# The w_out projection computed transposed, with the natural layout recovered through a scratch array

### What does this kernel compute?

```python
merged = sigmoid(gr + bg_r) * y_ret + sigmoid(gm + bg_m) * y_moba
x = x + merged @ w_out[layer]
h2 = rms_norm(x, norm2_g[layer])
x = x + jnp.square(jax.nn.relu(h2 @ w_up[layer])) @ w_down[layer]
...
return rms_norm(x, normf_g)
```

### What does the change do?

The w_out units are cut as 256 output channels by the full contraction and run transposed, the first two of them with tiles 0 to 5 of both ahead of tiles 6 and 7 of both. x^T is loaded as the residual, so the sum is x2^T directly. VectorE turns it in 32x32 blocks, four DMAs write the blocks to a scratch array in memory in runs of 128 bytes, and one DMA reads x2 back in natural layout.

```diff
-O_QK, O_NAT, O_GATE, O_RET, O_MOBA, O_OUT, O_UP = 0, 8, 13, 21, 25, 29, 31
+O_QK, O_NAT, O_GATE, O_RET, O_MOBA, O_OUT, O_UP = 0, 8, 13, 21, 25, 29, 33
...
-    units += [w_out[:, 4 * half:4 * half + 4, 512 * n:512 * n + 512] for half in range(2) for n in range(2)]
+    units += [w_out[:, :, 256 * n:256 * n + 256] for n in range(4)]
...
+    turned_to = turned.rearrange("(t j) (k a i) -> a j k t i", j=32, a=4, i=32)
...
             sp.wait_ge(rv_made, RET_HEADS)
-            sp.dma_start(nat_b[:, :, :], x_v).then_inc(x_again, 16)
+            sp.dma_start(x2_t.rearrange("p (q c) t -> p q (c t)", q=4), xt_v).then_inc(x_again, 16)
...
-            with sp.Fori(0, MLP_CHUNKS - 1) as c:
+            chunk(0)
+            chunk(1)
+            sp.wait_ge(blocks_made, 4)
+            for a in range(4):
+                sp.dma_start(turned_to[a], x2_blocks[32 * a:32 * a + 32, :, :].rearrange("p k (t i) -> p k t i", i=32)
+                             ).then_inc(blocks_out, 16)
+            chunk(2)
+            sp.wait_ge(blocks_out, 64)
+            sp.wait_ge(xt_lo, 2 * KD)
+            sp.dma_start(nat_b[:, :, :], turned_v).then_inc(x2_back, 16)
+            with sp.Fori(3, MLP_CHUNKS - 1) as c:
+                chunk(c)
...
             def x2_hi(n):
-                for k in range(4 * n, 4 * n + 4):
-                    act.wait_ge(xt_made, k + 1)
-                    nc.scalar.activation(act_b[:, k, 0, :], x_bank(k), ACT.Copy,
+                act.wait_ge(x2_made, n + 1)
+                for k in (2 * n, 2 * n + 1):
+                    nc.scalar.activation(act_b[:, k, 0, :], x2_t[:, k, :], ACT.Copy,
                                          scale=cols[:, 8 + k:9 + k]).then_inc(xt_hi, 1)
-            for u in range(U_OUT - 1, U_OUT + 3):
-                make_hi(*unit(u + AHEAD))
-            x2_hi(0)
-            x2_hi(1)
+            make_hi(*unit(U_OUT - 1 + AHEAD))
+            for n in range(4):
+                make_side(O_OUT + n)
+                if n < 3:
+                    make_hi(*unit(U_OUT + n + AHEAD))
+                x2_hi(n)
             make_hi(*unit(U_OUT + 3 + AHEAD))
...
             def residual(n):
...
-                output_wait(dve, o)
-                for t in range(2):
-                    part = nat_b[:, t, 512 * n:512 * n + 512]
-                    nc.vector.tensor_tensor(part, pair[o % 2][:, t, :], part, ALU.add).then_inc(x2_made, 1)
+                add_side(O_OUT + n, S_OUT + n, (O_OUT + n) % 2, branch[:, :, :])
+                dve.wait_ge(out_read, O_OUT + n + 1)
+                part = x2_t[:, 2 * n:2 * n + 2, :]
+                nc.vector.tensor_tensor(part, branch[:, :, :], part, ALU.add).then_inc(x2_made, 1)
...
+            def x2_turn(n):
+                dve.wait_ge(x2_made, n + 1)
+                nc.vector.transpose(x2_blocks[:, 2 * n:2 * n + 2, :].rearrange("p k t -> p (k t)"),
+                                    x2_t[:, 2 * n:2 * n + 2, :].rearrange("p k t -> p (k t)")).then_inc(blocks_made, 1)
-            for u in range(U_OUT - 1, U_OUT + 3):
-                make_lo(*unit(u + AHEAD))
-                if u == U_OUT + 1:
-                    residual(0)
-            x2_lo(0)
-            residual(1)
-            x2_lo(1)
+            make_lo(*unit(U_OUT - 1 + AHEAD))
+            for n in range(4):
+                residual(n)
+                if n < 3:
+                    make_lo(*unit(U_OUT + n + AHEAD))
+                x2_lo(n)
+                x2_turn(n)
             make_lo(*unit(U_OUT + 3 + AHEAD))
...
-            for u in range(U_OUT, U_MLP):
-                half, n = divmod(u - U_OUT, 2)
-                if half == 0:
-                    output_free(O_OUT + n)
-                pe.wait_ge(merged_lo, 2 * half + 2)
-                natural_unit(u, act_a, (O_OUT + n) % 2, half,
-                             between=(lambda: x2_turn(0)) if u == U_MLP - 1 else None)
+            for tiles in (range(0, 6), range(6, 8)):
+                for u in (U_OUT, U_OUT + 1):
+                    o = O_OUT + u - U_OUT
+                    if tiles[0] == 0:
+                        output_free(o)
+                        unit_ready(*unit(u))
+                    for n in range(2):
+                        ins = half_wide(u % SLOTS, act_a, o % 2, n, (merged_lo, 0, 2), tiles)
+                    if tiles[0]:
+                        ins.then_inc(units_used, 1)
+            for u in (U_OUT + 2, U_OUT + 3):
+                o = O_OUT + u - U_OUT
+                output_free(o)
+                wide_unit(*unit(u), act_a, o % 2)
...
                     if part == 0:
                         unit_ready(slot, rnd)
-                        pe.wait_ge(x2_made, 2 + 2 * half)
+                        output_free(O_UP + half)
...
-                    if part == 0 and half == 0:
-                        x2_turn(1)
```

More of the change, by code:

```diff
@@ L30 @@
 U_QK, U_NAT, U_GATE, U_RET, U_MOBA, U_OUT, U_MLP, U_END = 0, 8, 18, 26, 30, 32, 36, 68
-O_QK, O_NAT, O_GATE, O_RET, O_MOBA, O_OUT, O_UP = 0, 8, 13, 21, 25, 29, 31
-S_QK, S_GATE, S_RET, S_MOBA, S_UP = 0, 8, 16, 20, 24
+O_QK, O_NAT, O_GATE, O_RET, O_MOBA, O_OUT, O_UP = 0, 8, 13, 21, 25, 29, 33
+S_QK, S_GATE, S_RET, S_MOBA, S_OUT, S_UP = 0, 8, 16, 20, 24, 28
 MLP_CHUNKS = 8
@@ L100, in start_pieces, with hybrid_block @@
     return np.concatenate([xt, first.reshape(P, 4, QUARTER)], axis=2).transpose(1, 0, 2)
-def hybrid_block(nc, x, start, col_rows, weights, normf_g, consts, out):
+def hybrid_block(nc, x, start, col_rows, weights, normf_g, consts, turned, out):
     x_v = x[0].rearrange("(t p) d -> p t d", p=P)
     out_v = out[0].rearrange("(t p) d -> p t d", p=P)
+    xt_v = start.rearrange("q p c -> p q c")[:, :, 0:2 * T]
+    turned_v = turned.rearrange("(t p) d -> p t d", p=P)
+    turned_to = turned.rearrange("(t j) (k a i) -> a j k t i", j=32, a=4, i=32)
     with ExitStack() as ctx:
@@ L134, in hybrid_block @@
         ones = sb("ones", [P, P])
+        x2_t = nat_b[:, :, :].rearrange("p a b -> p (a b)").rearrange("p (k t) -> p k t", k=KD)
+        x2_blocks = nat_a[:, :, :].rearrange("p a b -> p (a b)").rearrange("p (k t) -> p k t", k=KD)
         rstd_row = sb("rstd_row", [P, T])
@@ L171, in hybrid_block @@
         x_again = sem("x_again")
+        blocks_made = sem("blocks_made")
+        blocks_out = sem("blocks_out")
+        x2_back = sem("x2_back")
         gf_loaded = sem("gf_loaded")
@@ L189, in hybrid_block @@
         row_made = sem("row_made")
-        xt_made = sem("xt_made")
         xt_hi = sem("xt_hi")
@@ L263, in output_wait @@
             else:
-                eng.wait_ge(units_used, U_OUT + 3 + o - O_OUT)
-        def x_bank(k):
-            return bank[k % 4][:, (k // 4) * T:(k // 4) * T + T]
+                eng.wait_ge(units_used, U_OUT + 1 + o - O_OUT)
         def x_first(k):
@@ L332, in _, with chunk @@
                 load(*unit(u))
-            with sp.Fori(0, MLP_CHUNKS - 1) as c:
+            def chunk(c):
                 load(UP_A[0], UP_A[1] + c)
@@ L538, in x2_squares @@
                 for t in range(2):
-                    act.wait_ge(x2_made, 2 * n + t + 1)
                     if n or t:
                         act.wait_ge(x2_sq, 2 * n + t)
+                    else:
+                        act.wait_ge(x2_back, 16)
                     nc.scalar.activation(junk[:, 0:512], nat_b[:, t, 512 * n:512 * n + 512], ACT.Square,
@@ L564, in up_side @@
                 act.wait_ge(units_used, used)
-                act.wait_ge(out_read, O_OUT + n)
+                act.wait_ge(out_read, O_UP + n)
                 nc.scalar.copy(side[:, :, :], pair[(O_UP + half) % 2][:, :, T:]).then_inc(side_made, 1)
@@ L862, in residual @@
             def residual(n):
-                o = O_OUT + n
                 if n == 0:
                     dve.wait_ge(x_again, 16)
-                output_wait(dve, o)
-                for t in range(2):
-                    part = nat_b[:, t, 512 * n:512 * n + 512]
-                    nc.vector.tensor_tensor(part, pair[o % 2][:, t, :], part, ALU.add).then_inc(x2_made, 1)
+                add_side(O_OUT + n, S_OUT + n, (O_OUT + n) % 2, branch[:, :, :])
+                dve.wait_ge(out_read, O_OUT + n + 1)
+                part = x2_t[:, 2 * n:2 * n + 2, :]
+                nc.vector.tensor_tensor(part, branch[:, :, :], part, ALU.add).then_inc(x2_made, 1)
             def x2_lo(n):
-                for k in range(4 * n, 4 * n + 4):
+                for k in (2 * n, 2 * n + 1):
                     dve.wait_ge(xt_hi, KD + k)
-                    nc.vector.scalar_tensor_tensor(out=act_b[:, k, 1, :],
-                                                   in0=x_bank(k),
+                    nc.vector.scalar_tensor_tensor(out=act_b[:, k, 1, :], in0=x2_t[:, k, :],
                                                    scalar=cols[:, 8 + k:9 + k], in1=act_b[:, k, 0, :].bitcast(F32),
                                                    op0=ALU.mult, op1=ALU.subtract).then_inc(xt_lo, 1)
```

(17 more changed lines are left out.)

### Where does the old version spend its time?

How to read it: one execution, slowest core, us unless ns; L and a number is a source line. 1 busy time by engine, 2 the same in 40 slices (tenths; PEclk the granted TensorE clock), 3 DMA queues, 4 the chain that set the end, 5 groups by cost and what they waited for, 6 DMA issues and landing times.

```text
span 413.2 us, 5440 instructions
## 1 busy us (share of the span) xinstructions
PE 404.9 (98%) x2126; PEld 345.2 (84%) x2126; DVE 269.7 (65%) x281; ACT 207.9 (50%) x262; POOL 45.1 (11%) x32
## 2 busy tenths in 40 slices
PE   8999999999999999999999999999999999999993
PEld 7888888887888888888888888888888888888882
DVE  3858765555878878557588588665556666655515
ACT  4876455433664755594454374444444334444414
POOL 0000780000023324200240000000000000000001
PEclk9999999999999999999999999999999999999998
DMA  8998845565524433836227358565555556550002
GB/s 236 419 411 335 297 148 200 189 219 187 187 103 148 157 102 115 339 121 212 82 102 305 103 203 306 203 205 203 182 180 174 186 192 203 203 203 0 0 0 102
DMA packets 12257, 77.07 MB, mean 187 GB/s; under 512 B 1488, under 2 KB 1744, under 8 KB 3792
## 3 DMA queue, kind: packets, MB, share of 16 engines
q1 hardware_dynamic: 11936, 76.29, 52.2%
q10 hardware_dynamic: 304, 0.54, 0.6%
HBM read 75.78 MB, written 1.05 MB: 186 GB/s over the span
## 4 chain that ended last, share of the span: by engine, by line
PE 95%; DMA 1%; issue 1%; DVE 1%; ACT 0%; ACTq 0%; POOLq 0%; POOL 0%; DVEq 0%
PE pair L993 31%; PE pair L1025 19%; PE pair L996 16%; PE heads L1218 11%; PE work L1218 5%; PE retv L1218 5%; PE pair L1054 2%; DMA staged<-start_dram 1%; PE pair L1059 1%; PE heads L1086 1%; PE work L1105 1%; PE heads L1094 1%; PE work L1112 0%; PE retv L1131 0%; PE retv L1121 0%
## 5 line engine op out<-in xcount | busy, mean ns | idle before, releaser
L630 DVE TENSOR_TENSOR w_lo<-w_raw,w_hi 128x2048 fp32r<-128x2048 f32 x65 | 154.5, 2380 | 47.5 <-ACT w_hi L392 47.5
L392 ACT CAST w_hi<-w_raw 128x2048 fp32r<-128x2048 f32 x65 | 123.8, 1911 | 25.0 <-PE pair L1025 22.1
L993 PE MATMUL pair<-act_b,w_hi 128*128 128x512 f32 x320 | 80.5, 392 | 0.0
L1025 PE MATMUL pair<-w_hi,act_a 128*128 128x512 f32 x224 | 69.9, 390 | 0.0
L993 PEld LDWEIGHTS pair<-act_b,w_hi 128*128 128x128 f32 x320 | 58.1, 188 | 10.8
L993 PE MATMUL pair<-act_a,w_hi 128*128 128x512 f32 x208 | 53.8, 400 | 0.0
L1025 PEld LDWEIGHTS pair<-w_hi,act_a 128*128 128x128 f32 x224 | 42.1, 188 | 8.8
L996 PEld LDWEIGHTS pair<-act_b,w_lo 128*128 128x128 f32 x320 | 44.2, 190 | 3.5
L996 PE MATMUL pair<-act_b,w_lo 128*128 128x256 f32 x320 | 45.2, 282 | 0.0
L993 PEld LDWEIGHTS pair<-act_a,w_hi 128*128 128x128 f32 x208 | 37.7, 188 | 8.2 <-issue 1.2
L1025 PE MATMUL pair<-w_lo,act_a 128*128 128x512 f32 x112 | 43.6, 389 | 0.0
(11 more groups left out here) (123 smaller groups left out, 446.6 us busy)
## 6 DMA issues: line engine op xcount, KB each, us to landing
w_raw<-weights_dram SPq DMA_DIRECT2D x66, 1024.0 KB, 4.8
nat_b<-x_dram SPq DMA_DIRECT2D x2, 1024.0 KB, 11.1
staged<-start_dram SPq DMA_DIRECT2D x2, 512.0 KB, 7.2
w_raw<-weights_dram SPq DMA_DIRECT2D x2, 512.0 KB, 8.7
out_dram<-nat_b SPq DMA_DIRECT2D x4, 256.0 KB, 2.2
staged<-start_dram SPq DMA_DIRECT2D x2, 256.0 KB, 4.4
staged<-start_dram ACTq DMA_DIRECT2D x2, 256.0 KB, 5.2
decay<-consts_dram SPq DMA_DIRECT2D x1, 512.0 KB, 11.9
```

Source lines behind the costliest of these rows:

```text
L392: nc.scalar.copy(w_hi[:, slot, :], w_raw[:, slot, :]).then_inc(hi_made, 1)
L630: nc.vector.tensor_tensor(w_lo[:, slot, :], w_raw[:, slot, :], w_hi[:, slot, :].bitcast(F32), ALU.subtract).then_inc(lo_made, 1)
L993: nc.tensor.matmul(into[:, :], view_hi[:, k, col:col + P], moving[:, k, :, :], start=(k == 0), stop=False)
L1025: ins = nc.tensor.matmul(pair[parity][:, t, :], moving[:, 4 * half + k, part, t * P:(t + 1) * P], w[:, k, :], start=(half == 0 and k == 0 ...
```

### What were the times without the change?

| | |
|---|---|
| time, median of 3 | 415.69 us (415.64 to 415.70) |
| profiled execution: its time / its span | 415.06 us / 413.2 us |
| TensorE busy | 404.9 us, 98% |
| VectorE busy | 269.7 us, 65% |
| ScalarE busy | 207.9 us, 50% |
| GpSimd busy | 45.1 us, 11% |
| share of TensorE in the chain that ended last | 95% |
| granted TensorE clock, mean | 0.996 of full speed |
| VectorE weight low part (128x2048), mean over the kernel | 2.380 us, and 2.29 us in the stages from w_out on |
| VectorE sum of an output and its side copy (128x512) | 0.690 us |
| ScalarE side copy (128x512) | 0.585 us |
| weight load of 1 MB, issue to landing | 4.8 us |

### Faster or slower?

Slower: a run takes 1.9% more time than it did.

| | before | after |
|---|---|---|
| time, median | 415.70 us | 423.33 us |
| range of the runs | 415.64 to 415.93 (5 runs) | 423.15 to 423.79 (5 runs) |
| ratio of after to before | | 1.0188, 95% interval 1.0176 to 1.0200 |
| span of the profiled execution | 413.2 us | 421.5 us |
| TensorE busy | 404.9 us, 98% | 405.6 us, 96% |

What follows compares the result with a forecast made beforehand. The prediction took TensorE, busy 98% of the span, to bound this stretch. It summed 415.7 - 1.25 + 4.6 + 1.6 = 420.7 us, rounded up to 421.0 for small hand-over gaps, range 418.8 to 425.5.

Steps and rivals of the forecast that it cites:

- wait on the merged tiles: First w_out unit: TensorE wants tiles 4 and 5 at 207.2 us, ready near 211.8; a 4.6 us stall.
- smaller wait on VectorE: Second w_up unit: its bank is wanted after 15.2 us, but VectorE reads output 3 about 16.8 us on; 1.6 us stall.
- the gain of 1.25 us: TensorE in w_out: sixteen transposes less give back 1.75 us, four transposed units cost about 0.5 us more.
- The clock behind the wait: TensorE after the stall: a lower clock would add several us; named as a risk, not in the sum.
- The scratch array behind the weights: 8,192 writes of 128 bytes ahead of weight loads, which have over 20 us to spare; longer writes would add several us.

### Why the kernel became slower, and what the prediction had right and wrong

The main cause: the first transposed w_out unit asks for the merged channel tiles 4 and 5 after four matmuls, at 207.66 us, and they exist at 213.26 us. TensorE, which had no idle wait there before, stood still for 5.65 us and then ran 3.9 us at half its clock (granted clock 0.50). When only the order of the tiles was changed (tiles 0 to 3 of both units first), the kernel took 416.8 us instead of 423.3; when the four block transposes were moved to the end of the stage as well, 415.8, against 415.7 before the change.

The prediction was 421.0 us, range 418.8 to 425.5, slower, for a wait on the merged tiles and a smaller wait on VectorE. The direction and both waits were right, and 423.3 us lies in the range; the sum behind 421.0 left out one cost and had three sizes off, of which two cancelled by luck: the gain of 1.25 us was too large by 0.45 and the second wait of 1.6 us too large by 0.5. Point by point:

- **TensorE's own work: a net gain of 1.25 us was forecast, about 0.8 us came.** The sixteen transposes (0.87 us for eight) are gone, 1.75 us. The four transposed units, without waits and clock loss, took 30.21 - 5.65 - 1.75 = 22.8 us, against 21.9 us for the four natural ones (22.76 - 0.87): 0.9 us more, where 0.5 was taken.
- **The wait for the merged tiles: 4.6 us forecast, 5.65 us measured.** This is the term that was mis-sized. VectorE's low part of these tiles was taken to run about 0.8 us, from a row that gave two such operations 2.54 us together. It ran 1.69 us, from 211.57 to 213.26. The same was there to be read before: the longest operation of that line took 1.71 us, the median 0.69. The likely reason is GpSimd's next sum, which ran beside it from 211.44 to 212.70; no run moved that sum, so this is argued from the traces and not shown by an experiment. The Trainium skill, in "SBUF — State Buffer", section "Who interferes with whom", says that a VectorE instruction with two inputs in SBUF, the on-chip memory, contends with a GpSimd instruction that reads it, that the lock is exclusive, and that the order of issue decides who is blocked. The trace agrees: GpSimd started 0.13 us ahead, and VectorE's operation ended 0.56 us after GpSimd's, near the 0.69 us that it takes alone; at 203.47 us, where VectorE started 0.04 us ahead, it took 0.69 us and GpSimd's sum 1.81 instead of 1.29.
- **The clock behind the wait: named as a risk that would add several us, left out of the sum, and it cost 1.75 us.** This is the step that failed. The granted clock went to 0.50 during the gap and returned at about 217.2 us. With unused matmuls in the gap the clock stayed at 1.00 and the kernel took 421.75 us instead of 423.33. The Trainium skill, in "TensorE: Matmul & The Clock Gate", section "What's actually happening", puts it so: "the default state is throttled, and activity releases the throttle." The two traces agree with that, 0.50 after an idle gap and 1.00 with the gap filled.
- **The wait on VectorE at the second w_up unit: 1.6 us forecast, 1.1 us measured.** The mechanism was right: with only the block transposes moved behind the stage the wait was gone and the kernel took 422.45 us. VectorE was as late as forecast: its last read ended 16.75 us after the first w_out output was complete (224.03 to 240.78; 16.8 forecast). The miss is on TensorE's side, which wanted the bank after 15.7 us (239.75) and not after 15.2.
- **The scratch array behind the weights: no cost forecast, none found.** From the first w_down matmul to the end the kernel took 166.54 us before and 166.55 us after. It was not run alone.

With the measured sizes the sum is 415.7 - 0.8 + 5.65 + 1.75 + 1.1 = 423.4 us, against 423.33 measured. The 0.8 us are what the profile leaves when the other three are taken off, so the sum ties the profile to the medians and does not test each term by itself. The w_out stage began 0.35 to 0.5 us later in the profiles of all five changed kernels than in that of the kernel before. The difference arises in the first 10 us, which no edit touched, and most likely belongs to that one execution of the old kernel: it took 415.06 us, less than any other run of that kernel (415.21 to 415.93).

The original form would not have lost this time, as its first two units used only tiles 0 to 3. That the new form lost 7.6 us says little about transposing w_out: with the tile order and the place of the block transposes both changed, the new form and the old are equal (415.8 and 415.7 us). Its trace suggests why: the gain on TensorE of about 0.8 us is taken again by a wait of 0.8 us, that of the second unit for a bank which VectorE reads late. No run removed that wait.

### What carries over to other kernels?

Where one engine is busy without a gap, write down for every new product when each of its operands is ready in the trace at hand, and cut the order of the contraction by that; here a gain of 0.8 us in work stood against 7.4 us (5.65 of waiting, 1.75 of slow clock) for two tiles asked for too early. Price a gap of several microseconds on TensorE with the slow clock behind it, and look at the minimum, median and maximum of an operation before taking one duration for it, above all where GpSimd runs beside VectorE. On an in-order engine, work that nobody waits for belongs behind the read that frees a bank.

### What did the hardware show that was not expected?

- GpSimd's sums of one shape took between 1.26 and 3.37 us. The timeline of GpSimd in the kernel after:

```profile
200.71 1.29 POOL L399 TENSOR_TENSOR qk<-staged 128x512 f32<-128x512 f32 x1 [24.64 <-DVE staged L854]
203.51 1.81 POOL L399 TENSOR_TENSOR qk<-staged 128x512 f32<-128x512 f32 x1 [1.52 <-DVE staged L854]
207.45 3.37 POOL L399 TENSOR_TENSOR qk<-staged 128x512 f32<-128x512 f32 x1 [2.13 <-DVE staged L854]
211.44 1.26 POOL L399 TENSOR_TENSOR qk<-staged 128x512 f32<-128x512 f32 x1 [0.62 <-DVE staged L854]
```

  The third, 3.37 us, began just after a weight low part of 2.29 us on VectorE (from 207.40); it is the first link of the chain that TensorE waited for. The second, 1.81 us, began just after an activation low part of 0.69 us (from 203.47). At the start of the other two VectorE was idle. No run changed what stood beside them.
- Matmuls on a constant tile, whose result nobody reads, kept the granted clock at 1.00 through a gap of 5.6 us. Without them two profiles differ though the gap is the same: the clock fell at about 210.4 and rose again at 217.2 us in the kernel after, and at 212.9 and 216.3 us with the block transposes moved late.
- Four writes of 256 KB in runs of 128 bytes landed in a median of 5.7 us, against 2.2 us for the output's writes of the same size in longer runs. Issuing the four kept the queue's engine for 7.7 us, from 258.94 us on.
- A block transpose of 128x512 float32 values took 0.706 us on VectorE, about as much as a sum of that shape (0.69 us).
